# Where the second weight unit of a stage is split, and by which engine: squares before the copy, half of the subtraction on GpSimd

## The edit

Three edits on three engines, all for the second unit of the next stage, at each of the five stage ends:

- ScalarE copies the unit's high part within `enter`, behind the squares of Y0 and Y1 and their root and ahead of the squares of x, and no longer at the end of the stage before.
- GpSimd subtracts the first half of the unit (128 x 1024) as soon as the copy is made; VectorE no longer does this half, and still does the second half at its old place.
- TensorE waits for GpSimd's half as well, ahead of `token_pair` of t = 0.

```diff
+        second_half_lo = sem("second_half_lo")
...
-            for l in range(1, L):
-                pool.wait_ge(hi_ready, stage_unit(3 * l - 1, 14))
-                small_parameters(l)
+            for s in range(1, STAGES):
+                if s % 3 == 0:
+                    pool.wait_ge(hi_ready, stage_unit(s - 1, 14))
+                    small_parameters(s // 3)
+
+                k = stage_unit(s, 1)
+                pool.wait_ge(bias_ready, 1)
+                if s > 1:
+                    pool.wait_ge(second_half_lo, s - 1)
+                pool.wait_ge(hi_ready, k + 1)
+                part = slice(0, 1024)
+                nc.gpsimd.tensor_tensor(wlo[:, k % RING, part], raw[:, k % RING, part], whi[:, k % RING, part].bitcast(F32),
+                                        ALU.subtract).then_inc(second_half_lo, 1)
...
                     pe.wait_ge(lo_ready, k + 2)
+                    pe.wait_ge(second_half_lo, s)
...
                     norm_root(s, t, POST)
                     if t:
                         turned_hi(s, 0, 1)
+                    else:
+                        split(stage_unit(s, 1))
                     for h in range(2):
                         square_x(s, t, h)
...
                 load_root_table()
-                split(last_unit(s) + 2)
...
                 output_hi(JOB_SWA)
-                sp(15)
...
-                split_half(stage_unit(s, 1), 0)
                 post(s, 0)
                 pre(s, 0)
                 split_half(stage_unit(s, 1), 1)
```

## The program it belongs to

```python
for l in range(2):
    h = rms_norm(x, ffn1_norm_pre[l])
    h = swiglu(h, ffn1_w_gate[l], ffn1_w_up[l], ffn1_w_down[l])
    x = x + 0.5 * rms_norm(h, ffn1_norm_post[l])
    h = rms_norm(x, mix_norm_pre[l])
    ...
    x = x + rms_norm(y, mix_norm_post[l])
    h = rms_norm(x, ffn2_norm_pre[l])
    h = swiglu(h, ffn2_w_gate[l], ffn2_w_up[l], ffn2_w_down[l])
    x = x + 0.5 * rms_norm(h, ffn2_norm_post[l])
```

## Baseline

| | |
|---|---|
| median of 3 executions | 961.98 us (961.67 to 962.05) |
| the profiled execution | 960.49 us, of which the span of the instructions is 958.7 us |
| TensorE matmul busy | 946.5 us, 99% of the span |
| TensorE weight loads | 822.2 us, 86% |
| VectorE busy | 655.7 us, 68% |
| ScalarE busy | 525.2 us, 55% |
| GpSimd busy | 25.2 us, 3% |
| mean granted TensorE clock | 0.999 of full |

### One profiled run, no edit

The page is one execution under the profiler, slowest core; times in us unless marked ns, Lnnn a source line. Parts: engine busy times, 40 slices in busy tenths (PEclk is TensorE's granted clock), DMA queues, the critical chain, the costliest instruction groups (busy, mean ns, idle before and its releaser), DMA issues.

```text
span 958.7 us, 13061 instructions
## 1 busy us (share of the span) xinstructions
PE 946.5 (99%) x5322; PEld 822.2 (86%) x5322; DVE 655.7 (68%) x927; ACT 525.2 (55%) x691; POOL 25.2 (3%) x44
## 2 busy tenths in 40 slices
PE   8999999999999999999999999999999999999997
PEld 6888888879987888888888888888899888888886
DVE  6865856686788865656687676657768887665664
ACT  6545445557775644544556444445687665544542
POOL 0310000000000003000000000000000000000000
PEclk9999999999999999999999999999999999999999
DMA  9688555446524767565466656655553266565541
GB/s 300 197 262 285 191 178 196 153 160 235 174 91 132 243 222 216 179 203 189 137 209 215 229 176 189 204 178 188 187 196 132 96 209 202 181 204 186 182 169 45
DMA packets 131613, 180.30 MB, mean 188 GB/s; under 512 B 4081, under 2 KB 114809, under 8 KB 131554
## 3 DMA queue, kind: packets, MB, share of 16 engines
q1 hardware_dynamic: 129362, 175.72, 56.0%
q0 software_dynamic: 2192, 3.76, 1.8%
HBM read 178.40 MB, written 2.63 MB: 189 GB/s over the span
## 4 chain that ended last, share of the span: by engine, by line
PE 86%; DVE 7%; ACT 3%; DMA 2%; issue 1%; SPq 0%; DVEq 0%
PE UP L418 30%; PE Y L445 23%; PE UP L423 16%; PE UP L705 7%; PE Y L433 2%; DMA raw<-in_ffn_w_up 2%; DVE wlo L1092 1%; PE Y L473 1%; ACT junk L811 1%; PE Y L475 1%; PE Y L479 1%; PE UP L453 1%; DVE xs L1156 1%; DMA raw<-in_w_in 1%; DVE x L1161 1%
## 5 line engine op out<-in xcount | busy, mean ns | idle before, releaser
L1092 DVE TENSOR_TENSOR wlo<-raw,whi 128x2048 fp32r<-128x2048 f32 x152 | 348.0, 2291 | 148.7 <-ACT whi L794 148.6
L794 ACT ACTIVATE whi<-raw 128x2048 fp32r<-128x2048 f32 x159 | 304.1, 1913 | 106.4 <-DMA raw<-in_ffn_w_gate 79.8
L418 PE MATMUL UP<-xT,whi 128*128 128x512 f32 x1280 | 304.7, 390 | 0.0
L418 PEld LDWEIGHTS UP<-xT,whi 128*128 128x128 f32 x1280 | 237.4, 188 | 47.5
L445 PE MATMUL Y<-whi,yT 128*128 128x512 f32 x736 | 206.5, 391 | 0.0
L423 PEld LDWEIGHTS UP<-xT,wlo 128*128 128x128 f32 x1280 | 164.1, 191 | 6.2
L423 PE MATMUL UP<-xT,wlo 128*128 128x256 f32 x1280 | 166.0, 283 | 0.0
L445 PEld LDWEIGHTS Y<-whi,yT 128*128 128x128 f32 x736 | 135.1, 188 | 25.7
L445 PE MATMUL Y<-wlo,yT 128*128 128x512 f32 x368 | 113.6, 390 | 0.0
L886 ACT ACTIVATE gate_small<-UP 128x512 f32<-128x512 f32 x40 | 23.8, 595 | 112.3 <-PE UP L423 112.3
L705 PE MATMUL UP<-xT,whi 128*128 128x256 f32 x448 | 82.2, 285 | 0.0
(11 more groups left out here) (200 smaller groups left out, 776.2 us busy)
## 6 DMA issues: line engine op xcount, KB each, us to landing
raw<-in_ffn_w_up SPq DMA_DIRECT2D x44, 1024.0 KB, 5.3
raw<-in_ffn_w_down SPq DMA_DIRECT2D x44, 1024.0 KB, 5.0
raw<-in_ffn_w_gate SPq DMA_DIRECT2D x43, 1024.0 KB, 5.4
raw<-in_w_in SPq DMA_DIRECT2D x20, 1024.0 KB, 5.6
raw<-in_w_out SPq DMA_DIRECT2D x8, 1024.0 KB, 5.0
gains<-in_ffn_norm_post SPq DMA_DIRECT2D x4, 512.0 KB, 5.8
shift_scratch<-shift_rows POOLq DMA_DIRECT2D x1, 1536.0 KB, 13.1
gains<-in_ffn_norm_pre SPq DMA_DIRECT2D x3, 512.0 KB, 6.5
```

The source lines that it names most:

```text
L418: nc.tensor.matmul(bank(UP, b + c), h[:, kt, c * P:c * P + P], xT[:, kt, :, :].rearrange("p h s -> p (h s)"), start=kt == 0, stop=False, s ...
L794: A.activation(whi[:, k % RING, :], raw[:, k % RING, :], ACT.Copy).then_inc(hi_ready, 1)
L1092: V.tensor_tensor(wlo[:, k % RING, :], raw[:, k % RING, :], whi[:, k % RING, :].bitcast(F32), ALU.subtract).then_inc(lo_ready, 1)
```

## Forecast, written ahead of the run

TensorE's waits at the five stage ends were taken to bound the change's effect; 5 D - 2.11 with D = 1.25 gave +4.14 us, so the 961.98 us median became 966.1 us, range 960.5 to 968.5.

## Measured

Change in run time: +0.38%.

The changed kernel takes 963.66 us (median of 8 executions, 963.19 to 964.92), the kernel before 960.55 us beside it (8 executions, 958.79 to 962.05). The ratio is 1.0038, 95% interval 1.0027 to 1.0048: slower by 0.4%, which is 3.7 us by the ratio and 3.1 us between the two medians. The profiled execution took 963.60 us with a span of 961.6; before it was 960.49 and 958.7.

What follows compares the result with a forecast made beforehand.

Steps and rivals of the forecast that it cites:

- What bounds: Five stage ends: TensorE's queue (3.04 us) binds at four, VectorE's (3.92 us) at the first, which loses 1.25 us.
- the hinge: Last `weigh_y` (Y3) of each stage end: the same serial chain follows, so its shift is the whole program's shift.
- Copy behind the squares: First stage end: `weigh_y` of Y1 comes 1.25 us after its bank's last matmul, 1.43 earlier; gain 1.25 us, elsewhere 0.
- The Copy in its new place: ScalarE, between root and square of x: 1.913 us Copy in a 1.91 us gap, delay taken as 0.
- GpSimd's length: G, GpSimd's 1024-element subtraction: taken as 2.2 us, between two passes (1.78 us, reads alone) and three (2.62 us).
- Exclusion: Stage ends: VectorE instructions with two SBUF tensors wait until GpSimd is through, holding L1147; +4.14 us in sum, chance 0.66.
- The sign of it: Stage ends: L1147 starts as GpSimd ends if right; starts while GpSimd runs if wrong.
- The term that was mis-sized: Norm of x: after GpSimd's end L1147 takes 0.16 us, then 0.65 us from the reciprocal to `weigh_x`.
- D: Delay of `weigh_x` at a stage end under contention: G - 0.95, so 1.25 us for G = 2.2.
- no contention: Rival: VectorE's columns run beside GpSimd, only the first end's 1.25 us gain is left, 960.7 us; chance 0.27.
- GpSimd late for TensorE: Rival: G passes some 5 us and `token_pair` waits for GpSimd at every end, 970 us and more; chance 0.03.
- The Copy that does not fit: Rival: Copy overruns its gap by over 0.17 us, squares of x and `weigh_x` slip at four ends, 961.4; chance 0.04.

Runs made afterwards that it cites:

- pointers in the norm of x: Changed kernel with the 128 x 1 norm-scale instructions taking scalar pointers only in the norm of x; ratio 1.0009 to the kernel before.
- pointers: Changed kernel with all three 128 x 1 norm-scale instructions taking second and third operands as scalar pointers; 968.81 us, ratio 1.0088 to the kernel before.
- one-read run: Changed kernel, but GpSimd copies one tensor of 2048 columns, then fills the first low half with zeros; 961.12 us, ratio 1.0007 to the kernel before.
- fills only: Changed kernel with GpSimd's subtraction replaced by memory fills of about its length, reading nothing; ratio 0.9991 to the kernel before.
- copy-first run: Changed kernel with ScalarE's Copy back at the end of the stage before, GpSimd subtracting once it is made; ratio 1.0006 to the kernel before.
- 512-column runs: Changed kernel with GpSimd subtracting 512 columns and zero-filling 512, or subtracting both in two pieces; ratio 0.9995 each to the kernel before, the latter 959.44 us.

## Review

### Why the prediction was right, point by point

- **What bounds.** The last `weigh_y` as the hinge held: the table accounts for the span to 0.1 us in the changed kernel and in most of the runs. The spans of the two pointer runs are 0.4 us (pointers in the norm of x) and 1.4 us (pointers) above what their ends and starts give. The pointers also stand in the norms of t = 1, behind the last `weigh_y`: from there to the first matmul of the next body it is 12.32 to 12.34 and 12.48 to 12.50 us, and 12.20 to 12.27 in the other runs. Five times some 0.09 and 0.25 us, with 0.2 us more behind the sixth stage in the pointer run, is the difference. In the one-read run some 0.3 us lie behind the sixth stage.
- **Copy behind the squares.** Right: `weigh_y` of Y1 comes 1.25 us behind its bank at all five ends, and with nothing held (fills only) the first end falls from 11.09 to 9.84, 1.25 us as predicted. How much of it a given execution has to win depends on when the load lands, as the copy-first run shows.
- **The Copy in its new place costs nothing.** Right: with fills, `weigh_x` still stands 4.50 us behind `weigh_y`.
- **GpSimd's length.** Taken as 2.2 us between two and three passes. It is 2.40 us alone, and 2.26 from the end of the addition at 292.42 to 294.68. The 2.2 was a choice between two bounds and not worked out, so that it lies so near is in part luck. The Trainium skill's figure ("GPSIMD Engine Reference", "Performance versus the Vector engine"), an estimated 2.25 us, agrees with the 2.26 and is 0.15 us short of the 2.40.
- **Exclusion.** Right, in its place and to the instruction: line 1147, now 1159, is held until GpSimd ends. The Trainium skill's rule ("SBUF — State Buffer", "Who interferes with whom") agrees with the runs: reads hold (1.41 us), writes do not (0.16 us), and where the recorded starts lie 0.16 us or more apart, whoever is second waits until the first ends.
- **The sign of it was named wrongly.** The prediction would have counted it as wrong if L1147 started while GpSimd runs, and it does: it is recorded from 293.28, at its old distance, with GpSimd running until 294.68. The hold does not show as a late start or as idle time but within the length, 1.41 us in place of 0.16. The other sign decides: `weigh_x` follows `weigh_y` by 5.57 us and not by 4.50.
- **The term that was mis-sized** is the way from GpSimd's end to `weigh_x`: I took 0.16 + 0.65 = 0.81 us, and it is 295.25 - 294.68 = 0.57. The held instruction is recorded as started and ends with GpSimd, so its own length is not paid again, and the reciprocal begins a little before it ends. With it D is 5.57 - 4.50 = 1.07 us, not 1.25; four ends lose 0.88 or 0.89 us each, not 1.07 or 1.08, and the first wins 0.35, not 0.17. The sum is +3.19 us in the profile, against +4.14; TensorE's wait ahead of the first transposes is 0.59 us in place of 0.8.
- **The time itself**, 966.1 us, stood on a median of 961.98 us for the kernel before; over the executions beside the result it was 960.55. The shift, 0.43% predicted, came out at 0.38%. The range, 960.5 to 968.5 us, was wide enough to take in no contention too; that the time lies in it says little for the mechanism. The held instruction is what shows it.
- **The rivals.** No contention: excluded by the length of 1.41 us and its match with GpSimd's end. GpSimd late for TensorE: not seen; TensorE waits for `weigh_x`, not for GpSimd, which is through at 294.68, ahead of the first transposes at 296.06. The Copy that does not fit: excluded by the fills.

### What to carry to other kernels

Before work goes to an idle GpSimd, look at which VectorE instructions read two SBUF tensors while it would run: one of 0.16 us on the chain lasted 1.41 us here, until GpSimd's instruction ended. Give GpSimd its reads where VectorE takes one operand from PSUM or a scalar pointer, or cut them into pieces that fit between, as the 512-column runs did. And count the serial chain, not the busy time: VectorE's busy time was no longer than before (655.3 us against 655.7), though the held time counts as busy, and the kernel was slower.

### What was not expected

How near the changed kernel stands to a larger loss. Its addition starts 1.32 us after `weigh_y` of Y1, so its second half starts about 0.67 us later, at 1.99, and GpSimd appears at 2.15 to 2.18: a lead of some 0.17 us. The pointer run used up just that, and three of its five ends lost 2.3 us against the kernel with fills (12.13 to 12.16 against 9.84 to 9.85), the other two 0.25. Two queues that meet within hundredths of a microsecond decided 2 us, differently at ends with the same code.
